# Choosing the key blocks of a sparse attention by a product of the exponentials on VectorE, in an eight-core decoder layer kernel

## The chip, the cores and the metric

The kernel runs on the eight cores of one Trainium2 chip. Each core computes half of the 256-token blocks of one of four sequences: core c takes batch c // 2 and the blocks of one parity. The cores do not talk to each other. The metric is the device time in microseconds of the slowest core, as the median of several runs.

## The reference

A decoder layer with two groups of four attention heads of 128 columns: a gated DeltaNet with chunks of 64 tokens, and a block-sparse attention (MoBA). Both come from one input projection and go into one output projection; a layer norm, a mixture of 16 experts and a second layer norm follow. Only the sparse attention bears on the change (`kb` are the keys in blocks of 256, `topk` is 3):

```python
kmean = jnp.mean(kb.astype(jnp.float32), axis=3)
gate = jnp.einsum('bhqd,bhnd->bhqn', qc.astype(jnp.float32), kmean)
gate = jnp.where(blk_ids < own, gate, NEG_INF)
_, sel = lax.top_k(gate, topk)
valid = sel < own
...
s_sel = jnp.where(valid[..., None], s_sel, NEG_INF)
...
s_own = jnp.where(kpos[None, :] <= qpos[:, None], s_own, NEG_INF)
p = jax.nn.softmax(jnp.concatenate([s_sel, s_own], axis=-1), axis=-1).astype(dtype)
```

So each query sees its own block up to its position, and three earlier blocks, those whose mean key has the largest product with it.

## The kernel before

**Stages.** `stage_proj` computes the projections, `stage_mix` both attentions, `stage_tail` the output projection, the norms, the router and the experts. All engines meet between the stages. The change is in `stage_mix`, and in one line of `declare_dram`.

**How `stage_mix` is ordered.** The order of every engine's work is written out by hand as one list of rounds, `rounds`: 33 tiles of 128 tokens with nine rounds each (NR = 9), 297 in all. In each round an engine issues its part of four pieces of work:

- `prep(t, r)`: the preparation of DeltaNet tile t, which inverts a triangular matrix by repeated squaring. Round 0 makes the decay matrix (L677, L678 on TensorE, `Dm` on ScalarE L876, `A1` on VectorE L958, `A0` on GpSimd L1055) and scales the transposed keys and values (`XW`, `KD`, `VB`, L960 to L962). Round 1 transposes (L695, ScalarE's `B0`) and, in an owned tile, makes `QK` (L965) of the bank and of GpSimd's `DQ` (L1057); GpSimd makes the first `Yk` (L1059). Rounds 2 to 6 square: TensorE writes H0 (L712), H1 (L718) and H2 (L734), ScalarE copies H0 to `Ak` (L881), VectorE copies H1 to `Bk` (L969) and adds H2 to `Yk` (L976). Round 6 also makes `QD` in an owned tile (L978), round 7 makes `TT` (L976 once more), round 8 `WT` (L748, ScalarE L885). The next tile's L677 waits for that eviction.
- `scan(t - 1, r)`: the recurrence of the tile before. In rounds 2 and 6 VectorE makes `Sbf` and `S32` (L984, L985) of a bank and of GpSimd's `Sg` (L1076, made in rounds 1 and 3 once the `S32` before is there). GpSimd makes `GM` for the next tile in round 4 (L1050), directly behind the second `Sg`.
- `scan_out`: the output of an owned DeltaNet tile. Every second pair of tiles is owned.
- one unit of the sparse attention. There are 288 units (h, j, n): for each of eight query blocks j and four heads h, the 2j + 2 key blocks n. So there is a unit in each of the first 288 rounds.

**A unit.** `scores(u)` writes 256 x 256 scores, transposed, into the bank S with two matmuls (L806). Where n = 2j + 1, the query's own block, a product of the identity with `caus` adds the causal mask (L809). For j > 1 and an earlier block, a product of one column of the identity, read 128 times, with `biasT` adds −30000 to the scores of the queries that did not choose the block (L811); this is so in 240 units. ScalarE takes the exponential of the whole bank into one of three buffers `PT` (L915). One round later `pv(u)` multiplies it with the values into the bank AO (four matmuls, L823); a column of ones in `V` gives the sum. After the last unit of a group of 2j + 2, VectorE divides (L995, L999), TensorE transposes (L830) and ScalarE copies into `yT` (L919). There is one bank S: the scores of a unit wait for the exponential of the unit before (`t_ex`).

**The choice** is made once ahead of the loop: gate products, the third largest of each row by `dve.max`, a comparison (1 or 0, in place in `gate`), then `gbias` = (gate − 1) x 30000, transposed by TensorE and copied by ScalarE to `biasT`, 64 rows (head and block) x 2048 queries.

**SP's queue** in this stage holds the loads `load(b)` of the DeltaNet inputs of tile pair b, two or four DMAs of 256 KB each, three buffers deep, and behind the loads 3 to 13 a pad of 1032 KB, which fills a part of `s_hx` in DRAM. GpSimd's queue holds 16 DMAs of 1536 KB that convert the experts' weights (L1068).

**VectorE's order** in a round is `prep`, `scan`, `attn_out`:

```python
for i, (t, r) in enumerate(rounds):
    if t < NTL:
        prep(t, r)
    if t:
        scan(t - 1, r)
    if i - 1 in ends:
        attn_out(ends.index(i - 1))
```

Of the kernel before, what the change touches and what calls it, by code (L numbers as in the profile page):

```python
# [7 lines left out]
ALU = mybir.AluOpType  # L8
# [13 lines left out]
NH = 4  # L22
# [30 lines left out]
def declare_dram(nc, C):  # L53
# [30 lines left out]
    C.s_zs = ds('s_zs', [NT_OWN, 128, 512])  # L84
    C.s_we = ds('s_we', [NEXP * 128, 3 * 8 * DEXP])
    C.s_hx = nc.dram_tensor('s_hx', [NTILE * TS, ROW], F32, kind="Internal").ap()
    C.d_out = nc.dram_tensor('out', [TOWN, D], F32, kind="ExternalOutput").ap()
# [500 lines left out]
def stage_mix(nc, C, sb, sem):  # L588
# [15 lines left out]
    gbias = sb('gbias', [128, NT_OWN, NH, NBLK], BF16)  # L604
    biasT = sb('biasT', [64, TOWN], BF16)
    betar, beta2, ln_r = (sb(n, [128, NTL, NH], F32) for n in ('betar', 'beta2', 'ln_r'))
# [23 lines left out]
    k_const, k_mask, k_nmask, k_caus = sem('k_const'), sem('k_mask'), sem('k_nmask'), sem('k_caus')  # L630
    k_we, k_pad = sem('k_we'), sem('k_pad')
    ld = [sem('ld%d' % i) for i in range(3)]
# [19 lines left out]
    for g, e in enumerate(ends):  # L652
        group_of.update({i: g for i in range(0 if g == 0 else ends[g - 1] + 1, e + 1)})
    rounds = [(t, r) for t in range(NTL + 1) for r in range(NR)]

    def hs(h, n=128):
        return slice(h * n, (h + 1) * n)
# [8 lines left out]
    with nc.Block() as block:  # L666
        @block.tensor
        def _(pe):
# [130 lines left out]
            def scores(u):  # L799
                h, j, n = units[u]  # L800
                qs = slice(j * 256, (j + 1) * 256)
                masked = n == 2 * j + 1 or j > 1
                if u:
                    pe.wait_ge(t_ex, u)
                for kh in range(2):
                    ins = pe.matmul(S[:, hs(kh, 256)], lhsT=kT[:, h, n * 256 + kh * 128:n * 256 + (kh + 1) * 128], rhs=qT[:, h, qs],  # L806
                                    start=(kh == 0), stop=(kh == 1 and not masked))
                if n == 2 * j + 1:
                    ins = pe.matmul(S[:], lhsT=C.ident_bf[:], rhs=caus[:], start=False, stop=True)  # L809
                elif masked:  # L810
                    ins = pe.matmul(S[:].rearrange("p (a q) -> p a q", a=2), lhsT=C.ident_bf[0:64, h * 16 + n:h * 16 + n + 1].to_broadcast([64, 128]), rhs=biasT[:, qs].unsqueeze(1).to_broadcast([64, 2, 256]),  # L811
                                    start=False, stop=True)
                ins.then_inc(t_sc, 1)

            def pv(u):
                h, j, n = units[u]
                g = group_of[u]
                pe.wait_ge(t_ex, u + 1)
                if n == 0 and g:
# [36 lines left out]
            for i, (t, r) in enumerate(rounds):  # L856
                if t < NTL:
                    prep(t, r)
                if i - 2 in ends:
                    attn_out(ends.index(i - 2))  # L860
                if r == 1 and t > 1 and owned(t - 2):
                    scan_out(t - 2)
                if t:
                    scan(t - 1, r)
                if i < NU:
                    scores(i)
                if 0 <= i - 1 < NU:
                    pv(i - 1)
            scan_out(NTL - 1)

        @block.scalar
        def _(act):
# [59 lines left out]
            act.wait_ge(c_bt, 1)  # L932
            act.activation(out=biasT[:, 0:1024], in_=S_bf[0:64, 0:1024], func=AF.Copy)
            act.activation(out=biasT[:, 1024:2048], in_=AO_bf[0:64, 0:1024], func=AF.Copy).then_inc(c_bT, 1)
            act.wait_ge(c_nw, 1)
            for i, (t, r) in enumerate(rounds):
                if t < NTL:
                    prep(t, r)
                if i - 2 in ends:
                    attn_out(ends.index(i - 2))  # L940
                if r == 1 and t > 1 and owned(t - 2):
# [8 lines left out]
        def _(dve):  # L950
# [29 lines left out]
            def scan(t, r):  # L980
# [5 lines left out]
                if r == 8 and owned(t):  # L986
# [4 lines left out]
                    dve.tensor_tensor(out=oz[:], in0=SO[:], in1=zs[(t // 4) % 2][:, t % 2, :], op=ALU.mult).then_inc(v_oz, 1)  # L991

            def attn_out(g):
                a = AO[:].rearrange("p (a k) -> p a k", a=2)
# [37 lines left out]
            dve.tensor_tensor(out=gate[:], in0=gate[:], in1=gmax[:, :, :, 2:3].to_broadcast([128, NH, NT_OWN, NBLK]), op=ALU.is_ge)._wait_ge(c_gmx, 1).then_inc(c_gs, 1)  # L1032
            dve.tensor_scalar(out=gbias[:], in0=gate[:].rearrange("p h t n -> p t h n"), scalar1=-1.0, scalar2=BIG, op0=ALU.add, op1=ALU.mult)._wait_ge(c_gs, 1).then_inc(c_gb, 1)
            dve.wait_ge(c_bw, 1)
            dve.wait_ge(c_br, 1)
            dve.wait_ge(c_q2, 1)
            for i, (t, r) in enumerate(rounds):
                if t < NTL:
                    prep(t, r)
                if t:  # L1040
                    scan(t - 1, r)
                if i - 1 in ends:
                    attn_out(ends.index(i - 1))

# [60 lines left out]
        def _(sp):  # L1105
# [18 lines left out]
            sp.dma_start(out=nw[:, 0:1], in_=C.d_nw).then_inc(k_const, 16)  # L1124
            for b in range(NBLK):
                load(b)
                if 3 <= b < 3 + NTILE:
                    sp.dma_start(out=C.s_hx[(b - 3) * TS:(b - 2) * TS, :].rearrange("(a p) k -> p a k", p=128), in_=C.d_pad.unsqueeze(1).to_broadcast([128, 2, ROW])).then_inc(k_pad, 16)
            sp.wait_ge(k_we, 16 * NEXP)
# [531 lines left out]
```

## Time and profile before

| | us |
|---|---|
| median of 3 runs | 1696.64 (1690.6 to 1696.73) |
| the profiled execution | 1698.39 |
| its span on the slowest core, core 1 | 1696.8 |
| spans of the eight cores | 1666.2 to 1696.8 |

Busy time in the span of core 1: TensorE 1322.0 us (78%), its weight loads 819.0 (48%), VectorE 917.0 (54%), ScalarE 790.9 (47%), GpSimd 753.6 (44%). The mean granted TensorE clock of the cores is 0.896 to 0.910 of full speed.

The profile is one execution. A row of a group names the source line, the engine, the operation, its output and inputs and their shapes, then how often it ran, its busy time, the mean of one in ns, and the idle time of the engine just ahead of it with what ended that. A row of the timeline gives start and duration in us. Times of matmuls overlap, as they are pipelined: the step from one start to the next tells what one costs. Full clock is 2.4 GHz, and a granted clock of 0.50 is 1.2 GHz.

### The profile page before, as it was taken

How to read it: one execution, taken by the hardware profiler on the slowest of the kernel's cores; microseconds unless marked ns; L12 is line 12 of the kernel's file. 1: busy time of each engine (PE TensorE's matmuls, PEld its weight loads, DVE VectorE, ACT ScalarE, POOL GpSimd, SP SyncE). 2: the span in 40 equal slices, each digit the busy share in tenths (PEclk: the TensorE clock that was granted, in tenths of full speed). 3: DMA queues.
4: the chain of work that ended last, by engine and by line, in shares of the span. 5: the costliest groups of instructions: out<-in, count | busy, mean ns of one | idle time of the engine just before them, and what ended most of it. 6: DMA issues, size and time to landing. Idle time of an engine off the chain costs nothing. (4 is left out here: it accounts for less than half of the span.)

```text
span 1696.8 us, 30477 instructions; the slowest of 8 cores (1666.2 to 1696.8 us)
## 1 busy us (share of the span) xinstructions
PE 1322.0 (78%) x10618; PEld 819.0 (48%) x10618; DVE 917.0 (54%) x1526; ACT 790.9 (47%) x1484; POOL 753.6 (44%) x725
## 2 busy tenths in 40 slices
PE   3877888898827888889888988873993198888882
PEld 1344434454425555555555555541672165565651
DVE  1854776777736666666565666652572034344442
ACT  1433444454426666665656666651330144444431
POOL 4734645555513333333343333431774116565645
PEclk8988999999959999999999999996995599899986
DMA  9904122311124334333333221115223976878750
GB/s 144 167 21 102 48 53 63 72 44 32 34 65 101 76 101 89 89 87 94 77 101 94 51 63 39 39 38 141 87 75 117 324 267 231 303 273 289 283 198 25
DMA packets 65073, 195.02 MB, mean 115 GB/s; under 512 B 7712, under 2 KB 33440, under 8 KB 58528
## 3 DMA queue, kind: packets, MB, share of 16 engines
q0 software_dynamic: 19680, 129.30, 28.9%
q1 hardware_dynamic: 45248, 63.78, 11.9%
q8 instruction: 93, 1.52, 0.4%
q14 instruction: 52, 0.43, 0.1%
HBM read 206.86 MB, written 69.36 MB: 163 GB/s over the span
## 5 line engine op out<-in xcount | busy, mean ns | idle before, releaser
L391 DVE SCALAR_TENSOR_TENSOR acc<-raw,cw,acc 128x512 f32<-128x512 f32 (+1 forms) x288 | 256.9, 895 | 141.3 <-ACT acc L343 106.1
L915 ACT ACTIVATE PT<-bank 128x512 bf16<-128x512 f32 x288 | 172.2, 598 | 112.9 <-PE bank L811 99.0
L1055 POOL TENSOR_TENSOR A<-A,beta 128x512 bf16<-128x512 f32 x32 | 33.2, 1036 | 375.4 <-DVE A L958 375.4
L267 PE MATMUL bank<-xT,wsl 128*128 128x512 bf16 (+1 forms) x768 | 173.2, 375 | 30.2 <-DMA wsl<-w_sl 20.4
L1272 PE MATMUL bank<-exT,W 128*128 128x256 bf16 x1408 | 172.9, 280 | 0.0
L1272 PEld LDWEIGHTS bank<-exT,W 128*128 128x128 bf16 x1408 | 140.3, 101 | 33.2 <-issue 6.8
L1484 DVE TENSOR_TENSOR t<-bank,sg 128x512 f32<-128x512 f32 x44 | 29.9, 681 | 217.3 <-PE bank L1272 217.3
L969 DVE CAST Bk<-bank 128x512 bf16<-128x512 f32 x128 | 88.2, 689 | 86.4 <-PE bank L718 86.3
L1284 PE MATMUL bank<-W,he 128*128 128x512 bf16 x352 | 96.3, 423 | 41.3 <-DVE he L1488 41.3
L267 PEld LDWEIGHTS bank<-xT,wsl 128*128 128x128 bf16 x768 | 77.3, 104 | 105.7 <-issue 55.9
L806 PE MATMUL bank<-qT,kT 128*128 128x256 bf16 x576 | 112.7, 277 | 12.7 <-ACT PT L915 12.6
L823 PE MATMUL bank<-V,PT 128*128 128x129 bf16 x1152 | 117.2, 225 | 1.1 <-ACT yT L919 0.7
L290 PE MATMUL bank<-wtk,xT 128*128 128x512 bf16 x384 | 101.5, 412 | 13.4 <-ACT V L350 7.2
L823 PEld LDWEIGHTS bank<-V,PT 128*128 128x128 bf16 x1152 | 70.5, 98 | 63.6 <-issue 59.5
L881 ACT ACTIVATE Ak<-bank 128x512 bf16<-128x512 f32 x160 | 95.5, 597 | 5.5 <-PE bank L712 4.5
L976 DVE TENSOR_TENSOR Yk<-bank,Yk 128x512 bf16<-128x512 f32 x128 | 87.4, 683 | 18.3 <-PE bank L734 18.3
L1549 POOL TENSOR_TENSOR hin<-hin,g 128x1024 f32<-128x1024 f32 x22 | 51.8, 2354 | 101.6 <-ACT hin L1369 101.4
L811 PE MATMUL bank<-biasT,ident_bf 64*128 64x512 bf16 x240 | 94.5, 394 | 0.0
L485 POOL TENSOR_TENSOR kT<-ta,tb 128x512 bf16<-128x512 f32 x32 | 50.9, 1590 | 82.3 <-DVE tb L407 82.3
L1076 POOL TENSOR_TENSOR Sg<-S,ex 128x512 f32<-128x512 f32 x64 | 66.5, 1039 | 40.8 <-DVE S L985 40.8
L1204 PE MATMUL bank<-wout,yT 128*128 128x512 bf16 x256 | 61.7, 398 | 26.4 <-DMA wout<-w_out 26.4
L958 DVE TENSOR_TENSOR A<-bank,Dm 128x512 f32<-128x512 f32 x32 | 22.1, 692 | 109.3 <-ACT Dm L876 109.3
(263 smaller groups left out, 2857.0 us busy)
## 6 DMA issues: line engine op xcount, KB each, us to landing
s_we<-w_e POOLq DMA_DIRECT2D x16, 1536.0 KB, 11.0
s_hx<-c_pad SPq DMA_DIRECT2D x11, 1032.0 KB, 7.0
hin<-s_hx SPq DMA_DIRECT2D x11, 1032.0 KB, 16.1
xT<-xT POOLq DMA_DIRECT2D x8, 1024.0 KB, 10.7
xt<-x_own SPq DMA_DIRECT2D x16, 512.0 KB, 4.0
wsl<-w_sl POOLq DMA_DIRECT2D x20, 256.0 KB, 40.6
s_kn<-qc SPq DMA_DIRECT2D x32, 128.0 KB, 1.8
s_vc<-vc SPq DMA_DIRECT2D x32, 128.0 KB, 1.8
```

Of the source, the lines that this page charges most:

```text
L267: ins = pe.matmul(bk[:, 0:n], lhsT=wsl[slice_of(u)][:, c, :], rhs=x[:, c, t0:t0 + n], start=(c == 0), stop=(c == 7))
L290: ins = pe.matmul(banks[5][:], lhsT=x[:, c, t0:t0 + 128], rhs=wtk[z][:, c, :], start=(c == 0), stop=(c == 7))
L391: ins = dve.scalar_tensor_tensor(out=acc[m][:, 0:w], in0=raw[m][:, k:k + w], scalar=cw[:, comp_of(u), k:k + 1], in1=acc[m][:, 0:w], op0=AL ...
L806: ins = pe.matmul(S[:, hs(kh, 256)], lhsT=kT[:, h, n * 256 + kh * 128:n * 256 + (kh + 1) * 128], rhs=qT[:, h, qs], start=(kh == 0), stop=( ...
L811: ins = pe.matmul(S[:].rearrange("p (a q) -> p a q", a=2), lhsT=C.ident_bf[0:64, h * 16 + n:h * 16 + n + 1].to_broadcast([64, 128]), rhs=b ...
L823: ins = pe.matmul(AO[:, qt * 256:qt * 256 + HD + 1], lhsT=PT[u % 3][:, kh * 256 + qt * 128:kh * 256 + (qt + 1) * 128], rhs=V[:, 2 * n + kh ...
L881: act.activation(out=Ak[k % 2][:], in_=H0[:], func=AF.Copy)._wait_ge(p_ha, 5 * t + k + 1).then_inc(e_a, 1)
L915: act.activation(out=PT[u % 3][:], in_=S[:], func=AF.Exp, scale=SCALE)._wait_ge(t_sc, u + 1).then_inc(t_ex, 1)
L969: dve.tensor_copy(out=Bk[k % 2][:], in_=H1[:])._wait_ge(p_hb, 4 * t + k + 1).then_inc(d_bb, 1)
L976: dve.tensor_tensor(out=out[:], in0=H2[:], in1=Yk[(k - 1) % 2][:], op=ALU.add)._wait_ge(p_hy, 5 * t + k).then_inc(d_y, 1)
L1272: ins = pe.matmul(bk[:, jc * 256:(jc + 1) * 256], lhsT=W[k % NW][:, w0:w0 + 128], rhs=xT[k // NX % 2][:, c, :], start=(c == 0), stop=(c == 7))
L1284: ins = pe.matmul(banks[2 * a + half][:], lhsT=he[k % 2][:, jc * 256 + a * 128:jc * 256 + (a + 1) * 128], rhs=W[k % NW][:, w0:w0 + 512], s ...
```

## The change

The choice is no longer added to the scores. `gbias` holds 1 or 0, and the transposed rows (`selT`) are stored in DRAM (`s_sel`, 64 x 2048 bf16). For each of the 240 units, now called `chosen`, SP loads the row of 256 values of its head, block and queries into all 128 partitions, one DMA of 64 KB, into one of eight slots `rows8`, which lie in the memory of `gate`. VectorE multiplies the exponentials in place by that row, read twice (`choose`), at the end of its part of the round after the exponential. The product with V waits for that multiply (`t_mk`) and comes two rounds behind the scores instead of one; the attention's output moves one round later on TensorE, ScalarE and VectorE. SP's loads and pads are spread between the row loads and no longer only behind one another.

```diff
@@ stage_mix, tiles
-    biasT = sb('biasT', [64, TOWN], BF16)
+    selT = sb('selT', [64, TOWN], BF16)
+    rows8 = gate[:].bitcast(BF16).rearrange("p h t n -> p (h t n)")
...
+    chosen = [u for u, (h, j, n) in enumerate(units) if j > 1 and n < 2 * j + 1]
+    place = {u: c for c, u in enumerate(chosen)}
@@ tensor
-                masked = n == 2 * j + 1 or j > 1
-                                    start=(kh == 0), stop=(kh == 1 and not masked))
+                                    start=(kh == 0), stop=(kh == 1 and n < 2 * j + 1))
-                elif masked:
-                    ins = pe.matmul(S[:].rearrange("p (a q) -> p a q", a=2), lhsT=C.ident_bf[0:64, h * 16 + n:h * 16 + n + 1].to_broadcast([64, 128]), rhs=biasT[:, qs].unsqueeze(1).to_broadcast([64, 2, 256]),
-                                    start=False, stop=True)
...
-                pe.wait_ge(t_ex, u + 1)
+                if u in place:
+                    pe.wait_ge(t_mk, place[u] + 1)
+                else:
+                    pe.wait_ge(t_ex, u + 1)
...
-                if i - 2 in ends:
-                    attn_out(ends.index(i - 2))
+                if i - 3 in ends:
+                    attn_out(ends.index(i - 3))
...
-                if 0 <= i - 1 < NU:
-                    pv(i - 1)
+                if 0 <= i - 2 < NU:
+                    pv(i - 2)
...
@@ vector
+            def choose(u):
+                c = place[u]
+                p = PT[u % 3][:].rearrange("p (a q) -> p a q", a=2)
+                dve.wait_ge(lm[c % 8], 16 * (c // 8 + 1))
+                dve.tensor_tensor(out=p, in0=p, in1=rows8[:, hs(c % 8, 256)].unsqueeze(1).to_broadcast([128, 2, 256]), op=ALU.mult)._wait_ge(t_ex, u + 1).then_inc(t_mk, 1)
...
-            dve.tensor_scalar(out=gbias[:], in0=gate[:].rearrange("p h t n -> p t h n"), scalar1=-1.0, scalar2=BIG, op0=ALU.add, op1=ALU.mult)._wait_ge(c_gs, 1).then_inc(c_gb, 1)
+            dve.tensor_scalar(out=gbias[:], in0=gate[:].rearrange("p h t n -> p t h n"), scalar1=1.0, scalar2=None, op0=ALU.mult)._wait_ge(c_gs, 1).then_inc(c_gb, 1)
...
-                if i - 1 in ends:
-                    attn_out(ends.index(i - 1))
+                if i - 1 in place:
+                    choose(i - 1)
+                if i - 2 in ends:
+                    attn_out(ends.index(i - 2))
@@ sync
-            for b in range(NBLK):
+            def row(u):
+                h, j, n = units[u]
+                c = place[u]
+                if c > 7:
+                    sp.wait_ge(t_mk, c - 7)
+                sp.dma_start(out=rows8[:, hs(c % 8, 256)], in_=C.s_sel[h * 16 + n:h * 16 + n + 1, j * 256:(j + 1) * 256].to_broadcast([128, 256])).then_inc(lm[c % 8], 16)
+
+            for b in range(3):
                 load(b)
-                if 3 <= b < 3 + NTILE:
-                    sp.dma_start(out=C.s_hx[(b - 3) * TS:(b - 2) * TS, :].rearrange("(a p) k -> p a k", p=128), in_=C.d_pad.unsqueeze(1).to_broadcast([128, 2, ROW])).then_inc(k_pad, 16)
+            sp.wait_ge(c_bT, 1)
+            sp.wait_ge(c_gb, 1)
+            sp.dma_start(out=C.s_sel, in_=selT[:]).then_inc(k_sel, 16)
+            sp.wait_ge(k_sel, 16)
+            for u in range(NU):
+                if u % 18 == 1 and u // 18 + 2 < NBLK:
+                    b = u // 18 + 2
+                    if b > 2:
+                        load(b)
+                    if 3 <= b < 3 + NTILE:
+                        sp.dma_start(out=C.s_hx[(b - 3) * TS:(b - 2) * TS, :].rearrange("(a p) k -> p a k", p=128), in_=C.d_pad.unsqueeze(1).to_broadcast([128, 2, ROW])).then_inc(k_pad, 16)
+                if u in place:
+                    row(u)
```

## Rows read from the trace of the kernel before

**Rows 1.** Windows: us, busy PE, PEld, DVE, ACT, POOL (instructions), granted clock, DMA share, GB/s
```profile
505.00:1134.00 629.00, 555.72 (x5628) 352.05 (x5627) 389.61 (x664) 397.77 (x813) 221.64 (x219) 0.98 0.33 77
819.80:823.20 3.40, 1.89 (x18) 1.04 (x17) 2.06 (x5) 2.04 (x5) 3.16 (x4) 1.00 0.00 0
823.20:830.00 6.80, 6.80 (x47) 4.52 (x46) 3.09 (x5) 2.57 (x5) 3.40 (x4) 0.50 0.00 0
```

**Rows 2.** Costliest groups of the stretch 505 to 1134 us
```profile
L811 PE MATMUL bank<-biasT,ident_bf 64*128 64x512 bf16 x240 | 94.5, 394 | 0.0
...
L712 PE MATMUL bank<-Ak,Bk 128*128 128x128 bf16 x512 | 49.8, 220 | 2.0 <-DVE Bk L969 2.0
...
L958 DVE TENSOR_TENSOR A<-bank,Dm 128x512 f32<-128x512 f32 x32 | 22.1, 692 | 109.3 <-ACT Dm L876 109.3
...
L999 DVE TENSOR_TENSOR atk<-bank,rec 128x256 bf16<-128x256 f32 x31 | 13.1, 424 | 5.3 <-DVE rec L995 5.2
```

**Rows 3.** Timeline: start us, us, engine; scores and next product, without and with bias
```profile
549.57 0.39 PE L806 MATMUL bank<-qT,kT 128*128 128x256 bf16 x2
...
549.80 0.39 PE L823 MATMUL bank<-V,PT 128*128 128x129 bf16 x4
...
806.53 0.38 PE L806 MATMUL bank<-qT,kT 128*128 128x256 bf16 x2
...
807.17 0.40 PE L823 MATMUL bank<-V,PT 128*128 128x129 bf16 x4
```

**Rows 4.** Source line L1488, VectorE: duration ns min/median/max
```profile
L1488 DVE TENSOR_TENSOR he<-t,gbs x44: 691/692/2109, 1360.9 to 1663.4; 128x512 bf16<-128x512 f32 x44
```

**Rows 5.** Timeline of one tile, VectorE, GpSimd and the ring's last TensorE steps
```profile
801.24 1.25 POOL L1057 TENSOR_TENSOR DQ<-Dm,ident_f 128x512 f32<-128x512 f32 x1
801.26 0.68 DVE L962 TENSOR_TENSOR VB<-bank,betar 128x512 bf16<-128x512 bf16 x1
...
802.51 1.15 POOL L1059 TENSOR_TENSOR Yk<-ident_bf,B 128x512 bf16<-128x512 bf16 x1
...
802.60 0.69 DVE L965 TENSOR_TENSOR QK<-bank,DQ 128x512 bf16<-128x512 f32 x1 [0.66 <-POOL DQ L1057]
...
803.62 1.04 POOL L1076 TENSOR_TENSOR Sg<-S,ex 128x512 f32<-128x512 f32 x1
...
804.76 0.69 DVE L984 TENSOR_TENSOR Sbf<-bank,Sg 128x512 bf16<-128x512 f32 x1 [0.21 <-PE bank L785]
...
805.37 0.68 DVE L985 TENSOR_TENSOR S<-bank,Sg 128x512 f32<-128x512 f32 x1
...
806.51 0.69 DVE L969 CAST Bk<-bank 128x512 bf16<-128x512 f32 x1 [0.46 <-PE bank L718]
...
807.19 1.04 POOL L1050 TENSOR_TENSOR GM<-masks,gg 128x512 f32<-128x512 f32 x1
...
808.05 0.69 DVE L969 CAST Bk<-bank 128x512 bf16<-128x512 f32 x1 [0.25 <-PE bank L718]
...
810.14 0.69 DVE L969 CAST Bk<-bank 128x512 bf16<-128x512 f32 x1 [0.80 <-PE bank L718]
...
814.42 0.69 DVE L976 TENSOR_TENSOR TT<-bank,Yk 128x512 bf16<-128x512 f32 x1
...
815.47 0.39 PE L748 MATMUL bank<-TT,XW 128*128 128x128 bf16 x4
...
815.89 0.60 ACT L885 ACTIVATE WT<-bank 128x512 bf16<-128x512 f32 x1
...
816.78 1.07 PE L677 MATMUL bank<-GM,masks 128*128 128x512 f32 x2
```

**Rows 6.** Timeline of the tail at 1403 us: GpSimd and VectorE
```profile
1403.03 2.35 POOL L1550 TENSOR_TENSOR hin<-hin,b 128x1024 f32<-128x1024 f32 x1
...
1403.83 2.10 DVE L1488 TENSOR_TENSOR he<-t,gbs 128x512 bf16<-128x512 f32 x1
```

**Rows 7.** Source line L1059, GpSimd: duration ns min/median/max
```profile
L1059 POOL TENSOR_TENSOR Yk<-ident_bf,B x32: 1149/1152/1157, 507.7 to 1120.2; 128x512 bf16<-128x512 bf16 x32
```

**Rows 8.** DMA issues: KB each, median us from issue to landing
```profile
s_hx<-c_pad SPq DMA_DIRECT2D x11, 1032.0 KB, 7.0
...
mkn<-s_kn SPq DMA_DIRECT2D x16, 256.0 KB, 2.7
```

More of the change, by code:

```diff
@@ L85, in declare_dram @@
     C.s_we = ds('s_we', [NEXP * 128, 3 * 8 * DEXP])
+    C.s_sel = ds('s_sel', [NH * NBLK, TOWN])
     C.s_hx = nc.dram_tensor('s_hx', [NTILE * TS, ROW], F32, kind="Internal").ap()
@@ L630, in stage_mix @@
     k_const, k_mask, k_nmask, k_caus = sem('k_const'), sem('k_mask'), sem('k_nmask'), sem('k_caus')
-    k_we, k_pad = sem('k_we'), sem('k_pad')
+    k_we, k_pad, k_sel = sem('k_we'), sem('k_pad'), sem('k_sel')
+    lm = [sem('lm%d' % i) for i in range(8)]
+    t_mk = sem('t_mk')
     ld = [sem('ld%d' % i) for i in range(3)]
@@ L932, in _ @@
             act.wait_ge(c_bt, 1)
-            act.activation(out=biasT[:, 0:1024], in_=S_bf[0:64, 0:1024], func=AF.Copy)
-            act.activation(out=biasT[:, 1024:2048], in_=AO_bf[0:64, 0:1024], func=AF.Copy).then_inc(c_bT, 1)
+            act.activation(out=selT[:, 0:1024], in_=S_bf[0:64, 0:1024], func=AF.Copy)
+            act.activation(out=selT[:, 1024:2048], in_=AO_bf[0:64, 0:1024], func=AF.Copy).then_inc(c_bT, 1)
             act.wait_ge(c_nw, 1)
@@ L938, in _ @@
                     prep(t, r)
-                if i - 2 in ends:
-                    attn_out(ends.index(i - 2))
+                if i - 3 in ends:
+                    attn_out(ends.index(i - 3))
                 if r == 1 and t > 1 and owned(t - 2):
```

## The prediction, made before the changed kernel ran

> **What bounds the kernel now.** I read the spans first (cores 1666.2 to 1696.8 us, the slowest is the one profiled), then the windows by stage. The stretch from 505 to 1134 us is the loop that the change touches: 629 us, with TensorE busy 88%, VectorE 62%, ScalarE 63%, GpSimd 35% [rows 1]. The groups of that stretch say who is late: TensorE's square step L712 waited for VectorE's copy only 2.0 us in all [rows 2]. So most rounds are TensorE's, which speaks for the change: the bias product L811 is 240 matmuls of 394 ns, 94.5 us [rows 2]. The timeline prices it more exactly. With bias the step from the scores (L806) to the next product (L823) is 807.17 − 806.53 = 0.64 us; without bias it is 549.80 − 549.57 = 0.23 us [rows 3]. A round that only TensorE paces would lose 0.41 us; 240 of them are 98 us. That is the largest possible gain.
>
> The loop is not only that. Each of 32 tiles runs a ring over nine rounds: L677, exponential, A on VectorE, A on GpSimd, transposes, QK, the copies Bk and sums Yk, Sbf and S, at last TT, L748, and L677 of the next tile. A ring is as long as its latencies. The idle share of VectorE lies mostly outside the dense part: 109 us of it stand in one place, before A, at the ring's head, where the multiply gains nothing from it [rows 2].
>
> **The change, part by part.**
> *Removed:* 240 bias products. In the rounds with L695 and L718 (rounds 0 to 2) TensorE waits for GpSimd and VectorE anyway and gains little; in the others up to 0.41 us, until the ring shows.
>
> *Added on VectorE:* 240 multiplies of 128x512 bf16, both inputs in SBUF. No row shows this operation. From below: the product L999 of 256 elements takes 424 ns [rows 2], which is 512 at two a cycle. From above: the two-input SBUF product L1488 takes 691 ns alone [rows 4]. I take 0.42 us, as the elements are packed 16-bit ones, and keep 0.69 as the upper end. Successive VectorE instructions start about 0.07 us earlier than their durations say (Sbf 804.76, S 805.37: 0.61 apart, 0.69 long [rows 5]), so a multiply takes 0.35 us of the queue, or 0.61 at the upper end. In all 84 us of VectorE, 146 at the upper end. The Trainium skill, "VectorE: DVE Perf Modes", section on the perf-mode tier table, has 16-bit tensor_tensor in SBUF at 2x; its errata-adjusted formula, with the measured constant of about 150 cycles, would be an estimate of 424 ns. No run here shows it yet.
>
> *The wait that comes with it.* L1488 reads two SBUF tensors, as the multiply will. It lasts 691 to 692 ns mostly, and 2109 at most [rows 4]; in the case shown GpSimd's product began at 1403.03 and ran 2.35 us to 1405.38, VectorE's began at 1403.83 and ended at 1405.93, 0.55 us behind [rows 6]. It stood until GpSimd was through. The loop's VectorE operations of now read one bank and at most one SBUF tensor, and GpSimd's Yk there has no spread at all, 1149 to 1157 ns [rows 7]. The multiply brings that waiting into the loop, both ways. The Trainium skill, "SBUF — State Buffer", section "Who interferes with whom", states it as a rule: a VectorE instruction with two SBUF inputs contends with a GpSimd instruction that reads SBUF, and the second to issue is blocked until the first ends. The trace agrees (2109 against 691 ns); by that rule the sum is the one below, without it the first rival's.
>
> *The ring, laid out* on the tile shown [rows 5], a multiply at the end of each VectorE round:
> - Round 0: ready at about 801.87 (behind VB, which starts 801.26 like DQ's 801.24), DQ on GpSimd until 802.49. It runs then; QK 802.60 becomes 802.84, and Yk (802.51) becomes 802.9 to 804.05.
> - Round 1: ready 803.45, Yk until 804.05, ends 804.4. Sg (803.62) becomes 804.45 to 805.5, so Sbf 804.76 becomes 805.55.
> - Round 2: S 806.15, multiply 806.75, Bk 807.1 instead of 806.51: 0.6 late. Sg, which needs S, waits for the multiply: 807.2; GM directly behind it 808.2 to 809.24 (it is 1.04 long, at 807.19 now).
> - Round 3: multiply ready 808.3, 0.1 us behind GM's start, runs at 809.24. Bk of round 4 starts at 809.6 instead of 808.05: 1.55 late.
> - Rounds 4 and 5: copy, sum, multiply are 0.61 + 0.61 + 0.35 = 1.57 us, about the present round. The present round 3 is 1.54 us (806.51 to 808.05) and round 4 is 2.09 (to 810.14), so 0.5 comes back: 0.9 to 1.0 late at round 6.
> - Round 6: one multiply between S and TT: 814.42 becomes 815.65. L748 815.47 becomes 816.45, the eviction WT behind it (815.89, 0.60 long) ends at 817.5, and L677 starts at 817.55 instead of 816.78: +0.8 us.
>
> Tiles without QK, QD and DQ come out alike, +0.7 to +1.1 in the same layout: yk stands in GpSimd's queue where DQ was, and GM is met again. With 240 of 288 rounds masked, that is 32 x 0.83 = 26.7 tiles of 0.8 us: **+21 us**.
>
> *Moved.* The product with V and the attention's output go one round later on TensorE, the output also on VectorE and ScalarE. PT has three buffers: the exponential of u needs product u−3, which TensorE has issued ahead of the scores of u. The product of u waits for VectorE's multiply one round back; the ring waits for the same engine, so I cost it at nothing, and one late round of VectorE at its own length if that cover goes. The last unit's output is due in round 290 of 297, ahead of the loop's end: nothing.
>
> *DMA.* 240 row broadcasts of 64 KB (15.7 MB) on SP's queue. Each may be issued eight multiplies ahead, at least 8 rounds of 1.54, 12 us. Ahead of it in the queue may be a pad of 1032 KB (7.0 us to landing) and loads (2.7 us) [rows 8]: 9.7 us, inside 12, so nothing; if a row is late by 2 us behind each of 11 pads, +22 us. The loads b > 2 now wait behind rows; they are issued some 40 rounds ahead of use. The table's store (256 KB) is through 24 rounds before its first row is used. GpSimd's queue has no new DMA, nor does ScalarE's.
>
> *Sum.* The profiled execution took 1698.4 us (span 1696.8); the median of the runs is 1.8 below. 1698.4 + 21 − 1.8 = 1717.6: **1718 us**.
>
> **The rivals.**
> *The waits do not bite (faster).* One mechanism: the multiply finds the port free, because in round 3 it is ready ahead of GM (0.1 us decides there), and in rounds 0 and 1 VectorE gets between DQ and Yk. The same layout with 0.35 us and no wait: Bk of round 3 at 806.33, of round 5 at 809.47, TT 814.0, L677 815.9, which is −0.9 us a tile, −24 us: 1673. The forecast has 0.62 + 0.60 + 0.93 = 2.15 us of waiting in a tile, 0.24 a multiply. Linear between them, it is even at 0.13: a multiply with a mean of 0.55 us decides, less is faster. For it: three coincidences must hold in each tile. Against it: instruction orders are fixed, so they repeat. 27%.
> *One element a cycle.* 0.26 us more for the seven multiplies that lie in the ring, 1.8 us a tile, +49 us: 1767. For it only that no row shows the packed rate for two inputs. 10%.
> *The clock.* From 819.8 to 823.2 TensorE was busy 1.89 of 3.4 us, and from 823.2 the granted clock was 0.50 for 6.8 us, in which it was busy throughout [rows 1]. The loop's mean is 0.98 now. With 94.5 us less work TensorE is busy some 70%, and such stretches come more often, above all at the ring's head. A round without bias would be 1.54 − 0.41 = 1.13 us of TensorE and 2.26 at half the clock, against the ring's 1.57; two to three such rounds in every tile are 1.4 to 2.1 us, taken as 1.5: 26.7 x 1.5 = +40, with the ports' 21: 1757. 17%.
> *Rows late:* +22 on top, 1740. 5%. That the change does not do what it says (the multiply finds the zeros in the choice, and no product is left on TensorE) I see nothing for: 1%, at about 1697.
>
> **How the numbers follow.** Forecast 40%, 1696 to 1735 by how often GM wins. The range reaches from 1680, which takes in the nearer half of the faster case, to 1766, which holds the clock's case and all but the end of the slow multiply. Within 0.5% (about what a measurement of this kernel can tell from no change) is 1688 to 1705: 11% from the forecast's near end, 2% from the first rival's and 1% for no change, 14 in all, given as 0.15. Faster is the rest of the first rival, 0.25; slower all else, 0.60.
>
> **What would show it.** Right: no L811; scores to product 0.23 us; multiply min about 420 ns and mean near 0.66, with a longest over 1 us; Yk and Sg on GpSimd now with spread; TensorE's L712 and L718 waiting tens of us for VectorE; loop about 650 us. Wrong: a mean under 0.55 and a loop under 629; a minimum near 690; a granted clock under 0.9 in the loop; VectorE waiting for the row DMAs.

## The result and the profile after

The changed kernel takes 1824.8 us (median of 4 runs, 1809.7 to 1858.6) against 1695.4 us (4 runs, 1690.6 to 1696.7): a ratio of 1.074, 95% interval 1.067 to 1.082. It is slower, as forecast, but by 129 us where 21 were forecast, and above the range's end of 1766. Now and then the cores of one die run an execution slower, at a lower clock, whatever the kernel: medians here take in all executions, ratios only the others (so 1824.8 / 1695.4 is not quite 1.074). The profiled execution took 1809.7 us, with a span of 1808.2; the spans of all cores are 1785.0 to 1808.2 us.

First, where: the windows of the changed kernel (columns as in [rows 1]), the loop and one bad stretch of it.

```profile
505.00:1240.00 735.00, 514.71 (x5150) 372.07 (x5148) 464.75 (x864) 375.65 (x777) 220.15 (x211) 0.86 0.60 85
...
636.00:652.00 16.00, 7.03 (x63) 5.15 (x63) 6.82 (x14) 4.45 (x8) 0.00 (x0) 0.66 0.47 56
```

From its first to its last scores the loop is 751 us long, mean of the cores (741 to 760), and was 632 (628 to 639). The rest of the kernel has its old length: 1042 to 1053 us now, 1037 to 1068 before. TensorE is busy 41 us less in this stretch than in [rows 1], and the loop is 119 us longer. Its granted clock fell from 0.98 to 0.86. In the stretch from 636 to 652 it was busy 44% at 0.66.

Next, who is late: groups of the loop of the changed kernel, then its multiply by source line and the DMA issues of its page.

```profile
L828 PE MATMUL bank<-V,PT 128*128 128x129 bf16 x1096 | 121.6, 240 | 73.8 <-DVE PT L1002 63.4 <-issue 5.6 <-ACT yT L924 4.0
L1002 DVE TENSOR_TENSOR PT<-PT,gate 128x512 bf16<-128x512 bf16 x231 | 113.8, 497 | 95.8 <-DMA gate<-s_sel 86.5 <-ACT PT L920 9.2
```

```profile
L1002 DVE TENSOR_TENSOR PT<-PT,gate x240: 408/416/1285, 555.1 to 1254.7; 128x512 bf16<-128x512 bf16 x120
```

```profile
s_we<-w_e POOLq DMA_DIRECT2D x16, 1536.0 KB, 22.7
gate<-s_sel SPq DMA_DIRECT2D x240, 64.0 KB, 16.8
s_hx<-c_pad SPq DMA_DIRECT2D x11, 1032.0 KB, 15.4
...
mkn<-s_kn SPq DMA_DIRECT2D x16, 256.0 KB, 10.6
```

VectorE waited 86.5 us, in 36 pieces, for rows of the choice, and behind it TensorE waited 63.4 us for the multiply. A row takes 16.8 us to land, against a lead of at least 12 us in the prediction. And it is not the rows alone: a pad takes 15.4 us instead of 7.0 and a load of mkn 10.6 instead of 2.7 [rows 8], the conversion of an expert's weights 22.7 instead of 11.0. The multiply itself is what was forecast at its shortest (408 ns), and has a mean of 504 over the cores, below the forecast's 660.

One such place, the timeline of VectorE in the changed kernel:

```profile
628.28 0.69 DVE L974 CAST Bk<-bank 128x512 bf16<-128x512 f32 x1 [3.70 <-PE bank L724]
...
631.64 0.68 DVE L981 TENSOR_TENSOR Yk<-bank,Yk 128x512 bf16<-128x512 f32 x1
634.77 0.43 DVE L1002 TENSOR_TENSOR PT<-PT,gate 128x512 bf16<-128x512 bf16 x1 [2.45 <-DMA gate<-s_sel]
...
635.79 0.68 DVE L974 CAST Bk<-bank 128x512 bf16<-128x512 f32 x1
```

The multiply stands at the end of VectorE's round, so the 2.45 us wait for its row delays the next copy Bk too, and with it the ring. SyncE's issue of a row lasts 474 ns in the median and 7232 at most; a long issue is no loss by itself, as the median is 320 and the longest 6593 in e5 below, which loses no time.

What the prediction said of undisturbed rounds is there. From the scores to the product it is 0.22 to 0.23 us with the choice, as [rows 3] had it without bias, and GpSimd's Yk has a spread now, where it had none [rows 7]. Timeline of TensorE, and the source line of Yk:

```profile
694.39 0.38 PE L811 MATMUL bank<-qT,kT 128*128 128x256 bf16 x2 [0.17 <-ACT PT L920]
694.61 0.39 PE L828 MATMUL bank<-V,PT 128*128 128x129 bf16 x4
```

```profile
L1072 POOL TENSOR_TENSOR Yk<-ident_bf,B x32: 1151/1282/1399, 497.3 to 1241.1; 128x512 bf16<-128x512 bf16 x32
```

### The profile page after: what moved, and what is told of

Read it like the earlier page. It is cut to its first block and busy times, and to the rows that moved or that the text cites. A ratio compares the mean times of both kernels' runs of the same rounds, so it can differ in the third digit from the quotient of the medians.

```text
span 1808.2 us, 30953 instructions; the slowest of 8 cores (1785.0 to 1808.2 us)
## 1 busy us (share of the span) xinstructions
PE 1292.4 (71%) x10378; PEld 850.6 (47%) x10378; DVE 1025.7 (57%) x1766; ACT 786.5 (43%) x1484; POOL 761.8 (42%) x725
## 5 line engine op out<-in xcount | busy, mean ns | idle before, releaser
L828 PE MATMUL bank<-V,PT 128*128 128x129 bf16 x1152 | 127.1, 239 | 75.3 <-DVE PT L1002 64.7
L1002 DVE TENSOR_TENSOR PT<-PT,gate 128x512 bf16<-128x512 bf16 x240 | 118.4, 498 | 95.8 <-DMA gate<-s_sel 86.5
L828 PEld LDWEIGHTS bank<-V,PT 128*128 128x128 bf16 x1152 | 93.7, 107 | 110.9 <-issue 98.8
L811 PE MATMUL bank<-qT,kT 128*128 128x256 bf16 x576 | 122.4, 298 | 18.9 <-ACT PT L920 9.0
L981 DVE TENSOR_TENSOR Yk<-bank,Yk 128x512 bf16<-128x512 f32 x128 | 87.4, 683 | 12.5 <-PE bank L740 12.5
L1560 POOL DMA_INDIRECT W<-s_we,wix_u x44 | 44.9, 1020 | 76.1 <-PE bank L1315 61.4
## 6 DMA issues: line engine op xcount, KB each, us to landing
s_we<-w_e POOLq DMA_DIRECT2D x16, 1536.0 KB, 22.7
gate<-s_sel SPq DMA_DIRECT2D x240, 64.0 KB, 16.8
s_hx<-c_pad SPq DMA_DIRECT2D x11, 1032.0 KB, 15.4
```

The lines of the kernel that those rows point to most:

```text
L828: ins = pe.matmul(AO[:, qt * 256:qt * 256 + HD + 1], lhsT=PT[u % 3][:, kh * 256 + qt * 128:kh * 256 + (qt + 1) * 128], rhs=V[:, 2 * n + kh ...
L1002: dve.tensor_tensor(out=p, in0=p, in1=rows8[:, hs(c % 8, 256)].unsqueeze(1).to_broadcast([128, 2, 256]), op=ALU.mult)._wait_ge(t_ex, u + 1 ...
```

## The experiments

Ratios are to the kernel before, run beside it on the same chip, with 95% intervals. "Loop" is from the first to the last scores, "at half" the time in it at the lower level of TensorE's clock (granted 0.5, so 1.2 GHz), both as means over the eight cores from the records of the profiled run. "Pauses" are TensorE's idle pieces of over 4 us in the loop, in us a core; the one for `wout` at its end, in every kernel, is not counted.

| kernel | us | ratio | loop | at half | pauses |
|---|---|---|---|---|---|
| before | 1695.4 | 1 | 632 | 37 | 0 |
| after | 1824.8 | 1.074 [1.067, 1.082] | 751 | 192 | 68 |
| e1 no loads | 1688.7 | 0.999 [0.996, 1.001] | 627 | 36 | 0 |
| e2 batched | 1691.1 | 0.999 [0.997, 1.002] | 626 | 36 | 0 |
| e3 no bias | 1676.5 | 0.987 [0.981, 0.992] | 602 | 46 | 0 |
| e4 full rows | 1667.4 | 0.986 [0.983, 0.988] | 608 | 16 | 0 |
| e5 distinct | 1689.1, one run | | 627 | 40 | 0 |
| e6 late weights | 1914.6, one run | | 634 | 47 | 6 |
| e7 sixteen slots | 1821.0 | 1.074 [1.066, 1.082] | 748 | 185 | 87 |
| e8 one input | 1668.4 | 0.984 [0.976, 0.991] | 608 | 25 | 0 |
| e9 rows beside bias | 1812.0 | 1.070 [1.063, 1.076] | 743 | 163 | 56 |
| e10 eight copies | 1684.7 | 0.995 [0.994, 0.997] | 626 | 36 | 0 |
| e11 two copies | 1729.2 | 1.025 [1.022, 1.028] | 664 | 88 | 17 |

### Is it the loads, or the multiply? (e1)

```diff
-                if u in place:
-                    row(u)
...
-                dve.wait_ge(lm[c % 8], 16 * (c // 8 + 1))
```

It leaves out the choice: the multiplies run, by whatever the slots hold.

> The changed kernel without its 240 row loads, the store of the table and the waits for them; VectorE multiplies by what the tile holds, so the choice of key blocks is left out of the result. Theory R (the rows come late): the 86.5 us in which VectorE waited for rows, and what they cost the ring behind them, go; the time falls to 1700 to 1725 us, near what the prediction summed up without them (1718), and the multiply keeps its mean of 0.50 us. Theory P (port waits, the ring and the clock): loads hardly matter, the time stays over 1780 us.

1688.7 us. All of the loss is gone with the loads. Of the rest of the change, what the removed product gains and what the multiplies, their waits and the later products cost cancel out: the ratio is 0.999. Windows and the multiply by source line:

```profile
505.00:1130.00 625.00, 491.07 (x5369) 350.19 (x5366) 485.52 (x899) 390.19 (x811) 227.38 (x218) 0.97 0.34 77
```

```profile
L1001 DVE TENSOR_TENSOR PT<-PT,gate x240: 406/416/1060, 552.1 to 1129.2; 128x512 bf16<-128x512 bf16 x120
```

The clock is 0.97 and the half-clock time is 36 us, as before. So TensorE's 94.5 us less work does not by itself bring the clock down.

### What about the loads is slow? (e5, e2)

e5 gives each of the 128 partitions a place of its own in DRAM to read, with the same number and size of packets. It leaves out the choice, since what it reads is K.

```diff
-in_=C.s_sel[h * 16 + n:h * 16 + n + 1, j * 256:(j + 1) * 256].to_broadcast([128, 256])
+in_=C.s_kn[n][:, h, :]
```

> The changed kernel with the row loads reading 128 different places of DRAM (rows of 512 bytes of the stored DeltaNet keys, 2 KB apart) instead of one row 128 times; the choice is left out of the result. Same count of packets and bytes, same slots. Theory A (reading one place of DRAM 128 times is what is slow): the packets get short, VectorE waits under 20 us for rows, under 1740 us. Theory D (the count of descriptors, 128 for each row, on SP's queue beside the big transfers): nothing changes, 1800 to 1830 us, 70 to 100 us of waiting for rows.

e2 lays the table out so that up to four rows lie together, and loads them with one DMA into one of four slots of 2 KB a partition: 72 DMAs and 9,216 packets instead of 240 and 30,720, with the same 15.7 MB. It computes the choice.

```diff
+    C.s_sel = ds('s_sel', [NBLK // 2, NH * NBLK, 256])
...
+                if n % 4:
+                    return
+                if m > 3:
+                    sp.wait_ge(t_mk, through[m - 4])
+                sp.dma_start(out=rows4[m % 4][:, 0:k * 256], in_=C.s_sel[j, h * 16 + n:h * 16 + n + k, :].rearrange("n q -> (n q)").unsqueeze(0).to_broadcast([128, k * 256])).then_inc(lm[m % 4], 16)
```

> The changed kernel with the table laid out so that the rows of up to four successive units lie behind one another: 72 DMAs of up to 2 KB a partition in place of 240 of 512 bytes, the same bytes, four slots of four rows. Theory R with the count of descriptors as its cause: the same 15.7 MB in a quarter of the packets arrive in time, VectorE waits under 15 us for rows, 1700 to 1735 us. Theory R with the bytes or with the 128-fold reading of the same DRAM row as its cause: rows stay late, over 1780 us. Theory P: over 1780 us too.

Source line of the row's load and window of e5:

```profile
L1143 SPq DMA_DIRECT2D gate<-s_kn x240: 319/320/6593, 519.9 to 1115.5; - x120
...
DMA to landing us min/median/max: 1.7/4.6/17.3
```

```profile
505.00:1130.00 625.00, 492.99 (x5345) 350.74 (x5343) 483.05 (x895) 388.12 (x809) 226.72 (x216) 0.96 0.49 102
```

Against 16.8 us a row lands in 4.6, and the kernel is at 1689.1. The count and the size of the packets are the changed kernel's, so they alone are not the cause; that all 128 read the same 512 B is. DMA share times length says what it costs the engines: 0.60 x 735 = 441 us in the changed kernel, 0.49 x 625 = 306 in e5, 0.34 x 625 = 212 with no rows. With 30,720 / 16 = 1,920 row packets on an engine, the rows cost 119 ns a packet when they share a place and 49 when they do not (what they slow in others is in it). The records of the row packets alone, mean of the cores, give 94 ns each in the changed kernel and 34 in e5. Half of them take 27 ns or less in both; in the changed kernel the slowest twentieth takes 480 or more. e2 shows the other way out: 128 readers still share a place, but with 2 KB at a time, and VectorE waits for no row.

### Would more lead have hidden it? (e7)

Sixteen slots of one row instead of eight: at least 24 us of lead instead of 12.

```diff
-                if c > 7:
-                    sp.wait_ge(t_mk, c - 7)
+                if c > 15:
+                    sp.wait_ge(t_mk, c - 15)
```

> The changed kernel with 16 slots of one row instead of 8, so that SP may run 16 rows ahead (as many rows as the batched kernel has room for), still one DMA of 512 bytes a partition for each row. Theory L (the rows are only late now and then, and a longer lead covers it): 1690 to 1720 us. Theory D (the queue delivers too few rows a microsecond on average while other transfers run): a longer lead helps little, over 1770 us.

1821.0 us, no gain. Yet on the slowest core VectorE's waits for rows fell from 86.5 to 7.5 us (2.7 for the slots in gate, 4.8 for those in gmax). Somebody else is late. Waits of TensorE in the loop of e7:

```profile
PE bank L719 <- issue: 25.8, 5, 11.0
PE bank L829 <- DVE PT L1003: 23.2, 32, 3.1
...
PE bank L741 <- issue: 17.6, 4, 8.2
...
PE bank L702 <- issue: 12.5, 1, 12.5
```

"issue" is time in which an engine waited for nothing that the profile shows. The longest, in the timeline:

```profile
908.23 0.27 PE L702 MATMUL bank<-ident_bf,A 128*128 128x128 bf16 x2 [0.97 <-POOL A L1069]
908.67 1.02 DVE L1003 TENSOR_TENSOR PT<-PT,gate 128x512 bf16<-128x512 bf16 x2
921.02 0.13 PEld L702 LDWEIGHTS bank<-ident_bf,A 128*128 128x128 bf16 x2 [12.70 <-issue]
921.03 0.39 PE L702 MATMUL bank<-ident_bf,A 128*128 128x128 bf16 x2 [12.53 <-issue]
```

TensorE stops in the middle of four transposes whose input is there, and the other engines soon stand still behind it. Windows ahead of it, of it and behind it:

```profile
902.00:908.50 6.50, 5.11 (x47) 3.21 (x47) 4.41 (x10) 4.46 (x16) 1.46 (x2) 1.00 0.65 119
908.50:921.00 12.50, 0.00 (x0) 0.00 (x0) 1.19 (x3) 0.00 (x0) 0.58 (x1) 0.55 0.67 75
921.00:926.90 5.90, 5.87 (x45) 4.90 (x46) 2.82 (x5) 3.45 (x6) 3.23 (x4) 0.50 0.74 126
```

The DMA engines alone stay busy, at 0.67. The clock falls in the pause, and the 5.9 us of full work behind it still run at 0.50: a pause is paid twice. The DMA records have a queue of kind "instruction" with packets of 16 KB. Beside four of this core's pauses (us, from and to):

```
TensorE idle          packet of instruction queue 8
 541.36 to  552.35     549.66 to  550.93
 840.14 to  849.52     847.30 to  848.20
 908.50 to  921.03     918.70 to  919.60
1010.63 to 1021.22    1019.00 to 1019.92
```

Over the eight cores there are 98 pauses, 87 us a core, and 95 end 0.8 to 2.5 us behind such a packet, half of them 1.30 to 1.48 us. With some 48 packets a core in the loop, 1.7 us behind each is 11% of the time, so chance would put 11 of 98 there. Whose code it is can be counted: the slowest core of e7 has 91 such packets and 23,339 recorded instructions of TensorE, the kernel before has 93 and 23,819 (seen on cores whose records are complete), 256 instructions a packet in both. DMA queues of e7, then of the kernel before:

```profile
q8 instruction: 91, 1.49, 0.4%
...
q8 instruction: 93, 1.52, 0.4%
```

And the pauses keep that step. On the six cores with complete records all 75 pauses of e7 come a whole multiple of 256 TensorE instructions apart; chance would put one in 256 at that place. TensorE waited for its own code. In the changed kernel 40 of 90 pauses end behind a packet, 31 of its 68 us a core; before the other 50 TensorE waited for the multiply (37) or the attention's output (13), so there the rows come late first.

The Trainium skill, "Runtime: NRT & Kernel Launch", section "Instruction fetch mechanics", says that each sequencer fetches its code in 16 KiB blocks by a DMA queue of its own, and calls the cost mostly hidden. The packet size agrees; before, with no pause, so does "hidden"; in e7 it is 85 us a core, and the measurement decides.

### Can rows slow the kernel with nobody waiting for them? (e9)

The kernel before, with its bias product, and the 240 row loads beside it. VectorE multiplies nothing, and only SyncE waits for the rows.

```diff
+                sp.dma_start(out=rows8[:, hs(c % 8, 256)], in_=C.s_sel[h * 16 + n:h * 16 + n + 1, j * 256:(j + 1) * 256].to_broadcast([128, 256])).then_inc(lm[c % 8], 16)
```

> The kernel before with the changed kernel's 240 row transfers added and nothing that uses them: the scores still get the bias product, VectorE multiplies nothing, and only SyncE waits for the rows. The table read is the additive one, which changes no byte count. The waits of sixteen slots pointed at code: with twice the slots VectorE hardly waited for rows, yet TensorE stood still 9 to 15 times on each core for 4 to 13 us, 58 to 102 us in sum, and on most cores each of these ends 1 to 2.5 us after a 16 KB packet of the instruction queue. Theory A (the rows' transfers hold up whatever else needs the DMA engines, TensorE's code among it, so that they cost time with no instruction waiting for a row): 1750 to 1810 us, TensorE again idle in pieces of over 4 us with no releaser, clock below before's. Theory B (the loss needs VectorE waiting for a row): 1690 to 1705 us, as before.

1812.0 us: the loads alone bring the ratio to 1.070, the whole change to 1.074. Groups of its loop and its DMA issues:

```profile
L828 PE MATMUL bank<-V,PT 128*128 128x129 bf16 x1120 | 123.2, 236 | 57.4 <-issue 56.4 <-ACT yT L924 0.3
```

```profile
gate<-s_sel SPq DMA_DIRECT2D x240, 64.0 KB, 16.3
s_hx<-c_pad SPq DMA_DIRECT2D x11, 1032.0 KB, 14.7
mkn<-s_kn SPq DMA_DIRECT2D x16, 256.0 KB, 12.6
```

65 of its 66 pauses end behind a code packet, and on the six cores with complete records all 50 come a whole multiple of 256 instructions apart. The loop is 743 − 632 = 111 us longer, and TensorE's records say by what: 73 us more idle, of which the pauses are 56, and 38 more busy with the same work. Of the 163 us at half the clock 30 lie in the pauses; TensorE was busy in 128, 91 more than before, which would cost at most half, 46. So the lower clock can account for the 38. The clock is a consequence of the pauses, as the windows of e7 show.

### How many readers of one place? (e10, e11)

The table stands eight times in DRAM (two times in e11), and each copy is read by 16 partitions (64). Both compute the choice.

```diff
-    C.s_sel = ds('s_sel', [NH * NBLK, TOWN])
+    C.s_sel = ds('s_sel', [8, NH * NBLK, TOWN])
...
+in_=C.s_sel[:, h * 16 + n, j * 256:(j + 1) * 256].unsqueeze(1).to_broadcast([8, 16, 256])
```

> The changed kernel with the table written eight times to DRAM, and sixteen partitions of each row's transfer reading each copy: still 240 transfers of 128 packets of 512 B, but one place is read 16 times and not 128 times. Theory A (many reads of one place are what is slow, in proportion to the readers of one place): rows land in 4 to 8 us, and the kernel takes 1685 to 1705 us. Theory B (any sharing of a place is as slow): 1790 to 1825 us, as the changed kernel. Between the two, 1720 to 1760 us, if sixteen readers are still slow enough to hold up code and loads in part.

> The kernel of eight copies with two: 64 partitions of a row's transfer read each place. Eight copies gave 1684.7 us and no stall, one copy 1820. Theory A1 (the cost goes with the readers of one place, as an even sum): half the extra, 1740 to 1770 us, rows landing in 8 to 12 us. Theory A2 (a place serves so many readers at no cost and more only slowly, and the loop has room for some): 1685 to 1720 us. Theory A3 (anything over a few readers is as slow as 128): 1790 us or more.

1684.7 us with eight copies, 0.995 [0.994, 0.997], and no pause. With two it is at 1729.2, which falls between the first two theories of e11. It looks like a cost that grows with the readers of a place, 45 us at 64 and 140 at 128 above the 1684.7 of 16. The window of e10, and VectorE's wait for rows and the issue of a row in e11:

```profile
505.00:1130.00 625.00, 487.81 (x5338) 348.54 (x5339) 482.90 (x894) 387.61 (x807) 228.37 (x217) 0.97 0.47 102
```

```profile
DVE PT L1002 <- DMA gate<-s_sel: 49.8, 11, 10.5
...
L1143 SPq DMA_DIRECT2D gate<-s_sel x240: 484/1398/13565, 521.8 to 1156.2; - x120
```

But the packets speak against that reading of e11. A row packet takes 94 ns in the mean with one copy, 28 to 29 with two and with eight (34 in e5): with 64 readers of a place it is as short as with one. What differs is how many row packets are under way at once: never more than 4 in e11, 13 to 15 in e10, 20 to 24 in e5 and the changed kernel. The reads of e11 and e10 are written with 2 and 8 as their outer dimension, and it seems (the records do not name the DMA engine) that each copy was then read by an engine of its own. If so, in neither do several engines read one place, and e11's 45 us are the price of rows that pass through few engines: the 128 packets of a row start within 1.5 us of each other in e11 and within 0.6 in e5, in the median, and an issue takes SyncE 1398 ns in the median, against 320. How the cost of sharing grows with the readers is therefore not shown; that eight copies take it away is.

Of e11's 22 pauses one alone ends behind a code packet: the rows are late at times, and the code is not.

### Does it need company? (e6)

The sixteen conversions of expert weights (`s_we`, GpSimd's queue) are issued behind the loop, all of them still ahead of their use.

```diff
-                elif r == 6 and t % 2 == 0:
-                    e = t // 2
-                    pool.dma_start(out=C.s_we[e * 128:(e + 1) * 128, :], in_=C.d_we[e * 128:(e + 1) * 128, :]).then_inc(k_we, 16)
...
+            for e in range(NEXP):
+                pool.dma_start(out=C.s_we[e * 128:(e + 1) * 128, :], in_=C.d_we[e * 128:(e + 1) * 128, :]).then_inc(k_we, 16)
```

> The changed kernel with the 16 conversions of the experts' weights (1536 KB each) issued behind the loop instead of inside it. The total grows by what they take there, so the loop is what counts: from the first scores to the last, 742 to 760 us in the changed kernel, 628 to 639 us before. Theory W (the rows wait behind the conversions' big packets on the shared DMA engines): the loop falls under 660 us and VectorE waits under 20 us for rows. Theory D without W (SP's queue alone can't deliver a row a round): the loop stays over 700 us.

The kernel as a whole is longer (1914.6 us, as the conversions now stand uncovered: 1262 to 1274 us outside the loop). The loop is what counts, and it is 634 us. Rows of one place land in 5.7 us when no conversion runs beside them, though a row packet still takes 69 ns in the mean. So, in this one run, it takes both to lose the time; what the two share in the DMA engines or in DRAM was not told apart.

### What was there to win? (e3, e4, e8)

e3 leaves out the bias product and puts nothing in its place, so blocks that were not chosen count.

```diff
-                masked = n == 2 * j + 1 or j > 1
+                masked = n == 2 * j + 1
```

> The kernel before without its 240 bias products and with nothing in their place: the choice of key blocks is left out of the result. It prices what the change can gain. If TensorE alone paces the rounds: 98 us less, about 1597 us. If the ring of the prediction sets the end (no gain in rounds 0 and 1, 0.1 to 0.4 us in the others): 50 to 70 us less, 1625 to 1645 us.

1676.5 us, by the ratio 23 us less: a quarter of the 98 at most that the prediction gave the removal (the loop of the profiled run is 30 shorter). TensorE is busy 76 us less in the loop, mean of the cores, and idle 47 more. That fits the ring as argued: on the slowest core its waits for A (L695), Bk (L712) and TT (L748) grow from 24 to 50 us in sum.

e4 keeps the product and gives it all 128 rows: biasT gets 64 rows of zeros, and it computes the same.

```diff
-lhsT=C.ident_bf[0:64, h * 16 + n:h * 16 + n + 1].to_broadcast([64, 128]), rhs=biasT[:, qs].unsqueeze(1).to_broadcast([64, 2, 256])
+lhsT=C.ident_bf[:, h * 16 + n:h * 16 + n + 1].to_broadcast([128, 128]), rhs=biasT[:, qs].unsqueeze(1).to_broadcast([128, 2, 256])
```

> The kernel before with the bias product over all 128 rows of the array instead of 64 (64 rows of zeros added to the tile). The timeline has 0.64 us from the scores to the product with V where the bias stands between, 0.23 us without it, and a product of 512 columns takes 0.22 us when it follows one of 128 rows. If the other 0.2 us come from the change between 128 and 64 rows, they go: 240 x 0.2 = 48 us of TensorE, of which the ring leaves 15 to 40 us, 1655 to 1680 us. If they come from the operands (one column read 128 times): no difference, 1690 to 1700 us.

1667.4 us, 0.986 [0.983, 0.988]: faster than both kernels. Timeline of a round with bias in e4:

```profile
805.59 0.38 PE L806 MATMUL bank<-qT,kT 128*128 128x256 bf16 x2 [0.33 <-ACT PT L916]
805.80 0.38 PE L811 MATMUL bank<-biasT,ident_bf 128*128 128x512 bf16 x1
806.02 0.39 PE L823 MATMUL bank<-V,PT 128*128 128x129 bf16 x4
```

From the scores to the product it is 0.43 us, where it was 0.64 with 64 rows and 0.23 without bias [rows 3]. It is so in all 240 units, within 0.01 us. The other 0.21 us of the bias product was no arithmetic but the change between 128 and 64 rows. What stays of the product costs little: leaving it out altogether (e3) is at 0.987, with a loop 6 us shorter. The Trainium skill, "TensorEngine Tiling (Array Packing)", section "Key Properties", says that a change of the tiling mode drains TensorE; here that is 0.21 us a unit. The source line of the bias product in the kernel before agrees: its weight load stood behind a piece without a releaser each time.

```profile
  issue: 51.6, 240
```

e8 is e1 with a maximum over 256 columns of PT in place of the multiply: about as long, but one input in SBUF. It too leaves out the choice.

```diff
-                dve.tensor_tensor(out=p, in0=p, in1=rows8[:, hs(c % 8, 256)].unsqueeze(1).to_broadcast([128, 2, 256]), op=ALU.mult)._wait_ge(t_ex, u + 1).then_inc(t_mk, 1)
+                dve.tensor_reduce(out=gmax[:].rearrange('p h t n -> p (h t n)')[:, c:c + 1], in_=PT[u % 3][:, 0:256], axis=AX.X, op=ALU.max)._wait_ge(t_ex, u + 1).then_inc(t_mk, 1)
```

> The kernel without loads (e1) with a maximum over 256 columns of the exponentials in place of the multiply: it takes VectorE about the same 0.41 us, but reads one SBUF tensor instead of two; the choice is left out of the result. e1's multiply has a mean of 0.525 us over a shortest of 0.405. If the 0.12 us of each that it waits for GpSimd's port lengthen the ring: 26 us less on VectorE, and 10 to 25 us less in all than e1's 1689 us. If those waits fall where VectorE would wait anyway: within 5 us of e1. By the prediction's layout it would be 45 us less.

```profile
L1001 DVE TENSOR_REDUCE gmax<-PT x240: 405/409/412, 554.6 to 1114.8; 128x1 f32<-128x256 bf16 x120
```

With one input no instruction is longer than 412 ns; with two (e1) the longest is 1060, the mean 527. The loop is 608 against 627 us, the kernel 1668.4 against 1688.7. GpSimd's Yk, at 1148 to 1389 ns in e1, is back at 1148 to 1159. The waits that come with the second input cost some 20 us (that e8 also writes one column only was not told apart).

## Why the prediction was wrong

The sign was right, the size was not, and the sign was right for the wrong reason. **The step that failed is the DMA one**: "9.7 us, inside 12, so nothing". It took the landing times of the kernel before, which has no row loads in it, and asked only whether rows are late behind them. It did not ask what 30,720 reads of shared places do to the queues' other work. They made everything slower, the rows themselves (16.8 us), pads, loads, conversions and TensorE's code. The range's bound for this, 22 us, stood on 2 us at 11 pads, and the rival "rows late" (5%) had a part of the mechanism with a fifth of its price. e9 measures the term alone: 1812.0 − 1693.3 (the kernel before, run beside it) = 119 us. That code comes by DMA and can be late was in no step.

Point by point:
- *Removed.* At most 98 us, "until the ring shows": e3 gives 23. The direction of the argument held.
- *Added on VectorE.* 0.42 us taken, 408 to 416 ns measured, in all kernels. The Trainium skill's formula in "VectorE: DVE Perf Modes", section "The TRN2 errata", gave an estimate of 424 ns, and the traces now agree. The rival of one element a cycle (10%) is out.
- *The wait that comes with it.* It exists (longest 1060 ns in e1; 20 us between e1 and e8). This was the rule of "SBUF — State Buffer", section "Who interferes with whom", in the Trainium skill that spoke against the change. But it is half the forecast's: a mean of 0.527 us, not 0.66. The prediction's own line between its two cases has the break-even at 0.55, and for 0.527 it gives −24 + 45 x (0.107 / 0.24) = −4 us; e1 is at 0.999, e10 at 0.995. Here only the size of the wait was off. In e1 the multiply waits in rounds 0, 1 and 3 and in no other, as laid out. But the waits are shorter, 0.41, 0.36 and 0.65 us where 0.62, 0.60 and 0.93 were laid out, and in rounds 1 and 3 they come in 67% and 73% of the cases: 1.1 us a tile for 2.15.
- *The clock* (17%). Its fall was real, 0.98 to 0.86, but not for the reason given. Less work alone leaves it at 0.97 (e1, e10). Where pauses come, it goes down, as the windows of e7 show.
- *Moved.* One round later for the product and the output: costed at nothing. TensorE does wait for the multiply, 28.4 us in e1 and 18.8 in e8, but e8's loop, with an instruction of the multiply's length and the later products, is only 6 us longer than that of e3, which has neither.
- *The first rival* (27%, 1673). Without port waits the kernel is at 1668.4 (e8), so the price was good. Its condition, that the waits do not bite, does not hold.

Had the rows been read from eight copies, the change would have been at 1684.7 us, 0.995: at the edge of the 0.5% that the prediction took for no change. What bounds its gain then is the ring and the port, not TensorE.

## What to carry to other kernels

When a change adds DMA traffic, price what it does to everybody on the DMA engines, not only whether its own data are in time; e9's way, adding the traffic to the old kernel with no user, measures it in one run. A row broadcast to 128 partitions from one 512 B place in DRAM was the worst of the forms tried: spread it over eight copies (0.995 against 1.074 here) or make each read longer (0.999). Two copies still gave 1.025, so look too at how many packets of a transfer are under way at once. And before an operation is moved to another engine, look at what it costs where it is: half of this bias product's price was the change from 128 to 64 rows, and 64 rows of zeros took it away for 0.986 of the time.

## What the runs showed of the hardware

- 128 reads of one 512 B place in DRAM, beside conversions on GpSimd's queue: 16.8 us to landing, against 4.6 for 128 places. Without the conversions, 5.7. A packet takes 94, 34 and 69 ns in the mean.
- With the reads written as 2 x 64, at most 4 packets of a row's transfer are under way at once, with 8 x 16 at most 15, with 128 over 20; the first costs 45 us more than the second.
- TensorE's code can come late: 12.5 us in one piece, 85 us a core in e7, and each such pause (75 of 75 on six cores) stands at the same place in a run of 256 instructions. It shows as "issue" in the middle of a group of matmuls whose inputs are there, and ends 1.3 to 1.5 us behind a 16 KB packet of the instruction queue.
- A change between products of 128 and of 64 rows and back is 0.21 us of TensorE.
- More lead in the buffers does not help when the traffic itself is the trouble: 1821.0 us with 16 slots, 1824.8 with 8.
